# Hybrid encoder block on eight cores: scaling of the output weights split between two sweeps, and the second conv weights requested two tiles sooner

### Which function is being tuned?

```python
def gla_direction(q, k, v, g, strict):      # chunked scan over the sequence, one direction
    ...
    def step(state, inp):
        qc, kc, vc, dc = inp
        o = jnp.einsum('bhcd,bhdv->bhcv', qc, state)
        state = dc[..., None] * state + jnp.einsum('bhcd,bhcv->bhdv', kc, vc)
        return state, o
    ...

def hybrid_mixer(h, w_in, ..., gla_norm_g, conv_w, conv_b, w_out):
    proj = jnp.einsum('bsd,de->bse', h, w_in)
    (q, k, v, z_a, lr_f, lr_b, b_gate, c_gate, h_c, z_c) = jnp.split(proj, idx, axis=-1)
    ...
    o = gla_direction(q, k, v, g_f, strict=False) + flip(gla_direction(flip(q), flip(k), flip(v), flip(g_b), strict=True))
    o = o * lax.rsqrt(jnp.mean(o * o, axis=-1, keepdims=True) + EPS) * gla_norm_g
    y_a = o.transpose(0, 2, 1, 3).reshape(bsz, s, GLA_V_W) * jax.nn.silu(z_a)
    u = c_gate * h_c
    conv = conv_w[0] * up[:, :-2] + conv_w[1] * up[:, 1:-1] + conv_w[2] * up[:, 2:] + conv_b
    y_c = b_gate * conv * jax.nn.silu(z_c)
    return jnp.einsum('bse,ed->bsd', jnp.concatenate([y_a, y_c], -1), w_out)

def reference(x, norm_g, ...):
    x = x + hybrid_mixer(rmsnorm(x, norm_g[0]), ...)
    return rmsnorm(x, final_g)
```

### Which lines change?

Blocks 0 to 3 of w_out are now scaled in the third forward sweep, one in every third chunk (19, 22, 25, 28), with the first load asked for two chunks ahead instead of one and each store (and the next load behind it) moved to the chunk after the scaling. Blocks 4 to 7 are scaled in groups 1 to 4 of the last reverse sweep. The first load of scaled blocks into wo now waits for blocks 0 to 3 alone, and the second comes after group 5 instead of after group 4. At the start, the weights wc1 are asked for when x tile 3 has landed instead of tile 5; x tile 8 waits for part 0 of wc1 instead of part 1, and x tile 9 for part 2 instead of part 3.

```diff
-SCALE_AT = (17, 19, 21, 23, 25, 27, 29)
+SCALE_AT = (19, 22, 25, 28)
...
@@ block.scalar, reverse sweep, after score_copy("A1", r - 1)
-                        if r == (NH - 1) * NG + 1:
-                            scale_w_out(7)
+                        if h == NH - 1 and r - r0 <= 4:
+                            scale_w_out(3 + r - r0)
...
@@ block.gpsimd, start
                 for part in range(4):
                     load_wc(0, part)
-                e.wait_ge(s_x[5], 16)
+                e.wait_ge(s_x[3], 16)
                 for part in range(4):
                     load_wc(1, part)
...
@@ block.sync, load_x
                     if t in (4, 5):
                         e.wait_ge(s_x[t - 2], 16)
-                    elif 6 <= t < 10:
-                        e.wait_ge(s_wc[t // 2 - 3][t % 2 * 2 + 1], 16)
+                    elif t in (6, 7):
+                        e.wait_ge(s_wc[0][2 * t - 11], 16)
+                    elif t == 8:
+                        e.wait_ge(s_wc[1][0], 16)
+                    elif t == 9:
+                        e.wait_ge(s_wc[1][2], 16)
...
@@ block.sync, load_wo
                     e.wait_ge(*full(("vz_lo", (NH - 1) * NG + 2 + j)))
                     for i in range(2):
-                        e.wait_ge(s_wost[i], 64)
+                        e.wait_ge(s_wost[i], 32 * (j + 1))
...
@@ block.sync, reverse sweep
                     for r in range(r0, r0 + NG - 2):
+                        if h == NH - 1 and 1 <= r - r0 <= 4:
+                            keep_w_out(3 + r - r0)
+                            if r - r0 < 4:
+                                stage_w_out(4 + r - r0)
                         store_t2(r)
                         if h and r == r0:
                             store_y(h * NG - 1)
-                        if h == NH - 1 and r == r0 + 1:
-                            keep_w_out(7)
-                        if h == NH - 1 and r - r0 in (3, 4):
-                            load_wo(r - r0 - 3)
+                        if h == NH - 1 and r - r0 in (3, 5):
+                            load_wo((r - r0 - 3) // 2)
...
@@ block.sync, forward sweep
                             if h == NH - 2:
-                                if n == SCALE_AT[0] - 1:
+                                if n == SCALE_AT[0] - 2:
                                     stage_w_out(0)
-                                if n in SCALE_AT:
-                                    c = SCALE_AT.index(n)
+                                if n - 1 in SCALE_AT:
+                                    c = SCALE_AT.index(n - 1)
                                     keep_w_out(c)
-                                    if c + 1 < 8:
-                                        stage_w_out(c + 1)
+                                    stage_w_out(c + 1)
```

### What did one profiled run look like?

How to read it: one execution, slowest core, us unless ns; L and a number is a source line. 1 busy time by engine, 2 the same in 40 slices (tenths; PEclk the granted TensorE clock), 3 DMA queues, 4 the chain that set the end, 5 groups by cost and what they waited for, 6 DMA issues and landing times.

```text
span 1190.0 us, 23214 instructions; the slowest of 8 cores (1183.7 to 1190.0 us)
## 1 busy us (share of the span) xinstructions
PE 1145.9 (96%) x6192; PEld 561.8 (47%) x6192; DVE 772.4 (65%) x1257; ACT 694.3 (58%) x1551; POOL 448.3 (38%) x687
## 2 busy tenths in 40 slices
PE   4899999999999999999999999999899999999995
PEld 2454444445544444554544445544344555554442
DVE  3588777766766767667677676755767655554333
ACT  5788667765555777555567765556777534442221
POOL 3133243236555232565543336544333422320000
PEclk9899999999999999999999999999999999999998
DMA  8667233106353100383511007546374647767762
GB/s 187 175 165 170 53 70 69 45 19 105 83 112 81 67 37 36 41 137 95 115 50 63 37 19 110 109 135 175 105 115 122 185 142 234 213 216 225 252 202 86
DMA packets 95727, 138.59 MB, mean 116 GB/s; under 512 B 36592, under 2 KB 69616, under 8 KB 95344
## 3 DMA queue, kind: packets, MB, share of 16 engines
q1 hardware_dynamic: 80320, 103.35, 30.5%
q0 software_dynamic: 15280, 33.76, 15.7%
HBM read 101.61 MB, written 46.14 MB: 124 GB/s over the span
## 4 chain that ended last, share of the span: by engine, by line
PE 84%; DMA 5%; DVE 3%; ACT 2%; issue 2%; SPq 2%; POOL 1%; DVEq 0%; ACTq 0%; POOLq 0%
PE ps L284 29%; PE ps L356 19%; PE ps L409 17%; PE ps L395 5%; PE ps L389 4%; DMA xt<-x 2%; DMA r<-w_out 2%; PE ps L442 1%; SPq L1219 1%; PE ps L333 1%; PE ps L328 1%; PE ps L496 1%; PE ps L312 1%; PE ps L331 1%; DMA wc<-w_cv 1%
## 5 line engine op out<-in xcount | busy, mean ns | idle before, releaser
L284 PE MATMUL ps<-hT,wc 128*128 128x512 bf16 x2048 | 468.6, 382 | 2.4 <-DMA wc<-w_cv 2.4
L284 PEld LDWEIGHTS ps<-hT,wc 128*128 128x128 bf16 x2048 | 199.0, 98 | 221.5 <-issue 11.9
L409 PE MATMUL ps<-whd,hT 128*128 128x512 bf16 x1024 | 230.8, 379 | 0.8 <-DVE t2r L833 0.8
L356 PE MATMUL ps<-wo,yt 128*128 128x512 bf16 x896 | 204.3, 379 | 0.0
L1099 POOL TENSOR_SCALAR sf<-T,Dall 128x256 bf16<-128x256 f32 x124 | 114.0, 919 | 173.7 <-DVE T L879 160.1
L409 PEld LDWEIGHTS ps<-whd,hT 128*128 128x128 bf16 x1024 | 99.0, 98 | 117.8 <-issue 9.1
L1091 POOL TENSOR_SCALAR sbs<-T,Dall 128x256 bf16<-128x256 f32 x124 | 113.0, 922 | 76.1 <-DVE T L860 74.5
L1063 POOL TENSOR_TENSOR yc<-t,sgz 128x512 bf16<-128x512 f32 x64 | 86.7, 1355 | 140.0 <-DVE t L750 140.0
L356 PEld LDWEIGHTS ps<-wo,yt 128*128 128x128 bf16 x896 | 87.6, 98 | 98.1
L545 ACT ACTIVATE junk_o<-ps 128x256 bf16<-128x256 f32 x128 | 48.7, 380 | 108.4 <-PE ps L333 100.7
L734 DVE TENSOR_TENSOR sgz<-ps,sgz 128x512 f32<-128x512 f32 x64 | 44.3, 692 | 102.1 <-ACT sgz L567 100.4
(11 more groups left out here) (103 smaller groups left out, 1776.1 us busy)
## 6 DMA issues: line engine op xcount, KB each, us to landing
xt<-x SPq DMA_DIRECT2D x32, 512.0 KB, 7.1
x<-x SPq DMA_DIRECT2D x32, 512.0 KB, 7.0
out<-r POOLq DMA_DIRECT2D x32, 512.0 KB, 5.4
t_scratch<-t2r SPq DMA_DIRECT2D x24, 512.0 KB, 2.8
t2r<-t_scratch SPq DMA_DIRECT2D x24, 512.0 KB, 4.8
wc<-w_cv POOLq DMA_DIRECT2D x32, 256.0 KB, 6.6
yT_scratch<-yc SPq DMA_DIRECT2D x64, 128.0 KB, 2.5
yt<-yT_scratch SPq DMA_DIRECT2D x16, 512.0 KB, 8.5
```

The lines of the kernel that those rows point to most:

```text
L284: ins = e.matmul(ps[:, b, :], lhsT=wc[c % 2][:, part, k, :], rhs=hT[:, g, k, :], start=(k == 0), stop=(k == KC - 1))
L356: ins = e.matmul(ps[:, b, :], lhsT=lhsT, rhs=wo[:, wo_at(c), half * 512:(half + 1) * 512], start=(c == 8), stop=(c == 7))
L409: ins = e.matmul(ps[:, b + j, :], lhsT=hT[:, group_of(r), k, tt * 128:(tt + 1) * 128], rhs=whd[:, k, 256:768], start=(k == 0), stop=(k == ...
```

### How long did it take before?

| what | value |
|---|---|
| time, median of 3 runs | 1191.56 us (1190.01 to 1347.94) |
| profiled execution: time / span of its slowest core | 1191.59 us / 1190.0 us |
| spans of the 8 cores | 1183.7 to 1190.0 us |
| busy share of the span | PE 96%, DVE 65%, ACT 58%, POOL 38% |
| chain that ended last | PE 84%, DMA 5%, DVE 3%, ACT 2%; DMA r<-w_out 2%, DMA xt<-x 2%, DMA wc<-w_cv 1% |
| PE idle before the conv matmuls (L284) | 2.4 us, ended by DMA wc<-w_cv |
| yt<-yT_scratch, 16 loads of 512 KB or less | 8.5 us from issue to landing |

### What happened to the run time?

Change in run time: -0.39%.

The changed kernel takes 1186.29 us in the median, the kernel before 1191.52 us. The ratio is 0.9961, with a 95% interval of 0.9951 to 0.9970: 4.6 us faster (3.6 to 5.8). The forecast was 9.5 us faster (1182 us). Some executions of these kernels are 6 to 19% longer, at a lower granted clock on one die or both; the ratios here leave them out, so they differ a little from the ratio of the medians.

What follows compares the result with a forecast made beforehand. The prediction took TensorE to bound the kernel nearly everywhere, so only its few microseconds of waiting could be won back. Sum: 1191 - 6.5 (third forward sweep) - 3 (start) + 0.5 (last reverse sweep) = 1182 us, range 1176 to 1189.

Steps and rivals of the forecast that it cites:

- a load has about a chunk more to land: Third forward sweep, w_out staging: four blocks, three chunks each, first asked for a chunk sooner, give back 6.5 us.
- SyncE's stores and transposes ahead of each request: Third forward sweep: each load still starts behind these, so most but not all of 8.3 us comes back.
- The 8.3 us between the third sweep and the others: Third to fourth head takes 232.47 us, second to third 224.15 us; the excess falls where w_out is staged.
- The start: Kernel start: asking for wc1 12 us sooner removes its wait and brings x tile 8 forward; net 3 us.
- What was forecast to pay for it: Kernel start: DMA engines were already 94% busy, so x tiles 4 and 5 will come later; net gain 3 us.
- The last reverse sweep: Three more scalings, about 1 us each, and the last wo load right before yt's first: 0.5 us added.
- the forecast's way to a slower time: Late yt, stretched reverse groups, tiles 4 and 5 starved, forward sweep keeping half its waits: about 1195 us.

### Why the gain was half of what was forecast

**The main cause.** The change scales fewer blocks in the third sweep, with three chunks for each instead of two, but it also moves the request for the next block one chunk later. Counted in chunks, the way from request to scaling stays two, as before: the kernel before asked for the next block in the chunk of a scaling and scaled it two chunks on; the changed kernel asks one chunk after a scaling and scales two chunks on from there. In the mean of the eight cores the request came 5.6 us after the scaling that frees the buffer, where it had come 1.6 us after it. So the loads stayed late: ScalarE waited 3.5 us for each of the three blocks behind the first, against 2.0 us for each of the six before. What the change gained is that the wait for the first block (5.3 us) is gone and that three loads are late instead of six. The single waits grew because the loads landed 6.0 us after their request instead of 4.8; why they did was not tried. With the store and the request alone put back into the chunk of the scaling, the request stood 8.2 us before the need, no load was waited for, and the sweep took 224.26 us in the mean of the cores, where the changed kernel took 228.1 and the kernel before 230.4; the kernel was then 8.6 us faster than before instead of 4.6.

**The step that failed.** The forecast said that "a load has about a chunk more to land" and took 6.5 us off the third sweep for it. That holds for the first block alone, whose load was asked for two chunks ahead of its scaling instead of one: ScalarE's wait for it, 4.5 to 6.2 us on the eight cores, was gone after the change. For the three others the diff shows both moves, later scaling and later request, and the forecast counted only the first. Measured: the sweep became 2.3 us shorter in the mean of the cores, and with the changed scaling of w_out alone, the start as before, the kernel was 1.9 us faster. The forecast did name SyncE's stores and transposes ahead of each request, but left only 8.3 - 6.5 = 1.8 us for them; 228.1 - 224.3 = 3.8 us of waits that the earlier request removes were left.

**The size of the prize.** The 8.3 us between the third sweep and the others were read on one core, the slowest. Over the eight cores the excess was 4.7 to 8.3 us, 6.2 us in the mean. A forecast of 6.5 us was a little more than the mean core had to give (6.1 us came back when no wait was left), which is the smaller part of the miss.

**What part of the wait counts.** ScalarE waited 11.8 us for blocks on core 3 after the change, in three pieces (3.75, 1.86 and 6.17 us), and only the last one reached TensorE, as 3.83 us of idle time. The rest of that core's excess of 5.2 us (229.3 against 224.1) is mostly clock: after the idle time the granted clock fell to 0.50, and from the end of the wait to the next head's first v and gate projection it took 6.2 us (830.64 to 836.82), against 5.1 us (824.96 to 830.09) for the same work in the kernel with the requests put back. In the kernel before, lateness reached TensorE by a second way too. TensorE's longest wait in this sweep was there, on every core, one of 2.1 to 2.4 us for a state from GpSimd (L1099). On core 3 GpSimd had waited 3.69 us for VectorE's conv sums (L750), and these stand in VectorE's program behind a gate that had waited 2.63 us for the late statistics. With the requests put back TensorE's wait for GpSimd is 0.4 us.

**The start** came out as forecast in size: with the start alone changed the kernel was 2.6 us faster, 3 were forecast. What was forecast to pay for it was a little off: x tile 4 did not come late and tile 5 hardly, but the two behind them did. On core 3 ScalarE took up tile 4 at 20.23 instead of 20.45 us, tile 5 at 24.45 instead of 23.77 us, tile 6 at 29.15 instead of 26.52, tile 7 at 33.05 instead of 29.91, but tile 8 at 37.43 instead of 39.08. TensorE's wait for wc1 (2.4 us) went, and one for ScalarE's copy (3.1 us), which stands behind tile 6's statistics, came in its place; what was won comes after them, with the tiles from 8 on: TensorE's wait for hT at 44.2 us (2.73 us, before the projection with wlr, L297) is 0.16 us after the change. The Trainium skill ("DMA: Bandwidth & Descriptors", section "Issuing engines are not separate DMA queues") says that transfers of all issuing engines share the same 16 DMA engines and interleave; the trace is in line with it: with GpSimd's earlier request for weights SyncE's x tiles 6 and 7 were taken up 2.6 and 3.1 us later.

**The last reverse sweep** cost nothing (0.5 us were forecast). Three more scalings of 1.14 us fitted into ScalarE's idle time, and with the later 1 MB load of wo in front of yt the first output projection matmul still came 95.5 us after the fourth head's first v and gate projection, as before. That yt would land too late, the forecast's way to a slower time, did not happen.

### What carries over to other kernels?

When a diff moves both a need and its request, count the distance from request to need before and after; spreading the needs out gives a load no time if the request moves with them. Put the request for the next load of a single buffer into the same step as the work that frees the buffer, ahead of the next step's issues in that queue. And read an excess on all cores, not on the slowest one alone, before it becomes the term of a sum.

### What did the runs show of the hardware that was not expected?

A single idle time of TensorE cost more than its length: 3.83 us of waiting were followed by a stretch at a granted clock of 0.50 (1.2 GHz) and about 1 us more for the same matmuls. This was core 3 of the changed kernel. Of its eight cores the clock fell so after this wait on five, with waits of 2.3 to 4.0 us, and stayed at 1.00 on three, with 1.8 to 2.4 us; the length of the wait alone does not tell the two apart (it fell after 2.34 us on core 4 and stayed after 2.43 us on core 0).

How late the staged blocks come differs from core to core though all run the same program: from the third to the fourth head it took 228.8 to 232.5 us before and 226.8 to 230.3 us after the change, but 224.23 to 224.30 us with the requests put back, when no load was waited for. Each of the two periods without staging agrees within 0.1 us on all cores. What makes the loads of one core slower than those of another was not tried.
